# Three layer norms of a streaming encoder step: statistics during the residual linear, normalisation at the next linear's eviction

**Profile.** One profiled execution on the slowest core, in us unless ns is written; L12 is line 12 of the kernel. 1 busy time (PEld: TensorE's weight loads), 2 busy tenths in 40 slices (PEclk: granted clock), 3 DMA queues, 4 the chain that ended last, 5 costly groups with the idle time before them and its releaser, 6 DMA issues.

```text
span 3065.8 us, 50961 instructions
## 1 busy us (share of the span) xinstructions
PE 3009.2 (98%) x20530; PEld 2844.9 (93%) x20530; DVE 2033.1 (66%) x2355; ACT 409.6 (13%) x753; POOL 66.2 (2%) x60
## 2 busy tenths in 40 slices
PE   8999999999999999999999997999999999999998
PEld 7988877898979899999999996888899999999997
DVE  5869656767637766666666668745776666666665
ACT  1031111002020311000110004221121000011002
POOL 0000000010000000000000002000000000000000
PEclk9999999999999999999999999999999999999999
DMA  7546544673525455555555552543355555555542
GB/s 235 164 148 213 184 149 153 220 247 118 171 89 165 125 165 166 166 165 161 164 164 166 164 165 78 179 137 114 120 169 165 166 165 164 159 165 166 165 159 87
DMA packets 442154, 489.32 MB, mean 160 GB/s; under 512 B 23682, under 2 KB 399256, under 8 KB 440664
## 3 DMA queue, kind: packets, MB, share of 16 engines
q1 hardware_dynamic: 430784, 453.04, 47.1%
q0 software_dynamic: 4432, 18.15, 1.7%
q10 hardware_dynamic: 6836, 16.73, 1.6%
HBM read 476.47 MB, written 11.40 MB: 159 GB/s over the span
## 4 chain that ended last, share of the span: by engine, by line
PE 95%; DVE 2%; ACT 1%; DMA 0%; issue 0%; ACTq 0%; DVEq 0%
PE ps L249 26%; PE ps L251 25%; PE ps L250 25%; PE ps L428 4%; PE ps L430 4%; PE ps L429 4%; PE ps L494 1%; PE ps L784 1%; PE ps L808 1%; PE ps L468 1%; DVE X L1744 1%; PE ps L775 0%; DVE RS L1733 0%; PE ps L763 0%; DMA XIN<-in_x_sample 0%
## 5 line engine op out<-in xcount | busy, mean ns | idle before, releaser
L1439 DVE TENSOR_TENSOR WL<-RAW,WH 128x1024 fp32r<-128x1024 f32 x864 | 1082.5, 1253 | 29.6
L1437 DVE CAST WH<-RAW 128x1024 fp32r<-128x1024 f32 x864 | 598.7, 693 | 736.4 <-PE ps L251 653.6
L249 PE MATMUL ps<-XH,WH 128*128 128x288 f32 x3504 | 1038.4, 296 | 21.0 <-DVE XL L1444 10.7
L251 PE MATMUL ps<-XH,WL 128*128 128x288 f32 x3504 | 1035.6, 296 | 0.0
L250 PE MATMUL ps<-XL,WH 128*128 128x288 f32 x3504 | 1035.4, 295 | 0.0
L249 PEld LDWEIGHTS ps<-XH,WH 128*128 128x128 f32 x3504 | 659.0, 188 | 28.9 <-DVE XL L1444 15.3
L250 PEld LDWEIGHTS ps<-XL,WH 128*128 128x128 f32 x3504 | 659.6, 188 | 0.1
L251 PEld LDWEIGHTS ps<-XH,WL 128*128 128x128 f32 x3504 | 659.4, 188 | 0.0
L251 PE MATMUL ps<-HH,WL 128*128 128x288 f32 x2048 | 604.4, 295 | 0.0
L250 PE MATMUL ps<-HL,WH 128*128 128x288 f32 x2048 | 604.2, 295 | 0.0
L249 PE MATMUL ps<-HH,WH 128*128 128x288 f32 x2048 | 603.8, 295 | 0.0
(11 more groups left out here) (266 smaller groups left out, 1828.7 us busy)
## 6 DMA issues: line engine op xcount, KB each, us to landing
RAW<-in_mlp_up SPq DMA_DIRECT2D x256, 512.0 KB, 3.7
RAW<-in_mlp_down SPq DMA_DIRECT2D x256, 512.0 KB, 3.4
RAW<-in_xa_wk SPq DMA_DIRECT2D x64, 512.0 KB, 4.3
RAW<-in_xa_wv SPq DMA_DIRECT2D x64, 512.0 KB, 3.7
RAW<-in_xa_wq SPq DMA_DIRECT2D x64, 512.0 KB, 3.4
RAW<-in_xa_wo SPq DMA_DIRECT2D x64, 512.0 KB, 3.4
RAW<-in_w_in SPq DMA_DIRECT2D x44, 512.0 KB, 3.9
RAW<-in_w_out SPq DMA_DIRECT2D x32, 512.0 KB, 3.9
```

The lines of the kernel that those rows point to most:

```text
L249: nc.tensor.matmul(out, wh, xh, start=start, stop=False)
L251: return nc.tensor.matmul(out, wl, xh, start=False, stop=stop)
L1437: V.tensor_copy(WH[:, h, :], RAW[:, s, :]).then_inc(split_hi, 1)
L1439: V.tensor_tensor(WL[:, h, :], RAW[:, s, :], WH[:, h, :].bitcast(f32), ALU.subtract).then_inc(chunk_split, 1)
```

**Starting point.**

| quantity | value |
|---|---|
| median of 3 runs | 3068.19 us (3067.14 to 3070.39) |
| profiled execution | 3067.59 us, span 3065.8 us |
| TensorE busy | 3009.2 us (98%) |
| TensorE weight load busy | 2844.9 us (93%) |
| VectorE busy | 2033.1 us (66%) |
| ScalarE busy | 409.6 us (13%) |
| granted TensorE clock, mean | 0.996 |
| chain of waits, by engine | PE 95%, DVE 2%, ACT 1% |
| that chain enters the mean's matmuls (L468) of ln00, ln01, ln11 at | 728.23, 1005.62, 2196.00 us |
| and the first low part (L1739) of each norm at | 745.21, 1022.60, 2212.97 us |
| VectorE, 128x576 sum from PSUM (L1702) and 128x1152 subtraction (L1726) | 755 ns, 1349 ns |
| VectorE, 128x288 with two operands (L1739), reciprocal (L1733) | 515 ns, 1953 ns |
| ScalarE, 128x288 with bias (L1182) and KT copy (L1211) | 521 ns, 603 ns |
| TensorE, 288-column matmul with ones (L468), mean of one | 406 ns |

**Task.**

```python
def layer_norm(x, g, b):
    mu = jnp.mean(x, -1, keepdims=True)
    var = jnp.mean(jnp.square(x - mu), -1, keepdims=True)
    return (x - mu) * lax.rsqrt(var + LN_EPS) * g + b
...
for l in range(DEPTH):                       # DEPTH = 2
    mix = rec_attn_mixer(x, ...) if l % 2 == 0 else pool_mixer(x, ...)
    x = layer_norm(DN_ALPHA * x + mix, ln_g[l, 0], ln_b[l, 0])                      # ln00, ln10
    x = layer_norm(DN_ALPHA * x + cross_attention(x, ..., xa_wq[l], xa_wo[l]),
                   ln_g[l, 1], ln_b[l, 1])                                          # ln01, ln11
    x = layer_norm(DN_ALPHA * x + sq_relu_mlp(x, mlp_up[l], mlp_down[l]),
                   ln_g[l, 2], ln_b[l, 2])                                          # ln02, ln12
```

**Modification.** For ln00, ln01 and ln11, the mean of the first two tiles of X is taken early in the residual linear as a shift; every finished pair of tiles is shifted, squared, added up, scaled by the norm's gain g and split while the linear goes on, with ScalarE now casting the weight chunks of that linear. The next linear runs on g·(x - shift), with two more columns (g and the norm's b) behind the 288 rows, so its matmuls have 290 columns. Mean and variance are finished during its first block. Each eviction then multiplies by the inverse root, adds the mean term times the g column (VectorE) and adds the b column (ScalarE). X itself is normalised during that linear. The fixed parts of GpSimd's adding up and the extra matmuls of these norms go. Fori loops of the affected phases on VectorE and ScalarE are unrolled. The other three norms stay.

```diff
+NX = T + 2
...
+    XHX = sb("XHX", [P, NK, NX], lay["XH"], f32r)
+    XLX = sb("XLX", [P, NK, NX], lay["XL"], f32r)
+    XH, XL = XHX[:, :, 0:T], XLX[:, :, 0:T]
...
-        def chunk_mms(h, bank, rhs, first, final):
+        def chunk_mms(h, bank, rhs, first, final, width=T):
...
-                    mm = product(ps[:, bank + m, 0:T], WH[:, h, w], WL[:, h, w], xh, xl,
+                    mm = product(ps[:, bank + m, 0:width], WH[:, h, w], WL[:, h, w], xh, xl,
...
+        def residual_linear(name, ln, **given):
+
+            def shift(j):
+                if j == 5:
+                    pe.wait_ge(*reached(f"{name}_out0", 1))
+                    for t in range(2):
+                        last = nc.tensor.matmul(ps[:, 4, 0:T], ONES[:, :], X[:, t, :], start=t == 0, stop=t == 1)
+                    last.then_inc(sem(f"{ln}_c"), 1)
+
+            linear_body(name, 0, after=shift, **given)
...
+        def before_norm(name, ln, prior, source):
...
+            for b in range(2):
+                linear_body(name, 0, before=(f"{prior}_out", 4), blocks=(b,), ready=None if b else ready, source=source,
+                            width=NX)
+                if b == 0:
+                    pe.wait_ge(*reached(f"{ln}_fold", 2))
+                    nc.tensor.matmul(ps[:, 4, 0:T], ONES[:, :], DA[:, 0, :], start=True, stop=True)
+                    nc.tensor.matmul(ps[:, 5, 0:T], ONES[:, :], DB[:, 0, :], start=True, stop=True
+                                     ).then_inc(sem(f"{ln}_var"), 1)
...
-        residual_sums("wout")
-        variance("ln00")
+        residual_linear("wout", "ln00", before=("mem_out", 8), source=mixed)
...
+            if l == 0:
+                pe.wait_ge(*reached("wq0_q", 8))
             scores(0)
...
+        def cast(c):
+
+            act.wait_ge(load_sem[c % RAW_SLOTS], loaded_count(c))
+            act.wait_ge(chunk_used, c - SPLIT_SLOTS + 1)
+            A(WH[:, c % SPLIT_SLOTS, :], RAW[:, c % RAW_SLOTS, :], ACT.Copy).then_inc(split_hi, 1)
...
+        def scaled_rows(ln, l, s, g):
+
+            act.wait_ge(*reached(f"{ln}_rs", 3 + 2 * g))
+            for k in range(4 * g, 4 * g + 4):
+                A(X[:, k, :], X[:, k, :], ACT.Identity, scale=LNG(l, s, k), bias=LNB(l, s, k)
+                  ).then_inc(sem(f"{ln}_x"), 1)
...
+            if l == 0:
+                for p in range(8):
+                    act.wait_ge(*reached("wq0_z", p + 1))
+                    for m in range(2):
+                        last = A(QX[:, 2 * p + m, :], QX[:, 2 * p + m, :], ACT.Identity, bias=WGB[:, p % 2, m, 1:2])
+                    last.then_inc(sem("wq0_q"), 1)
+                    if p >= 4:
+                        scaled_rows("ln00", 0, 0, p - 4)
...
+        def residual_low(name, ln, l, s, high, low, prior=None):
...
+            for p in range(8):
+                c = c0 + 4 * p + AHEAD + 1
+                low_part(c)
+                if p >= 2:
+                    shifted(p - 1)
+                low_part(c + 1)
+                if p >= 2:
+                    lows(p - 1)
+                low_part(c + 2)
+                if p >= 2:
+                    added(p - 1)
...
+                mixed(p)
...
+                low_part(c + 3)
...
+        def statistics(ln):
+
+            dve.wait_ge(*reached(f"{ln}_var", 1))
+            chain(V.tensor_copy(MR[:, :], ps[:, 4, 0:T]))
+            chain(V.tensor_tensor(RS[:, :], MR[:, :], ps[:, 4, 0:T], ALU.mult))
+            V.tensor_tensor(RS[:, :], ps[:, 5, 0:T], RS[:, :], ALU.subtract).then_inc(sem(f"{ln}_fold"), 1)
+            dve.wait_ge(*reached(f"{ln}_root", 1))
+            V.reciprocal(RS[:, :], RS[:, :]).then_inc(sem(f"{ln}_rs"), 1)
...
+        def norm_rows(ln, g):
+
+            xg = X[:, 4 * g:4 * g + 4, :]
+            V.tensor_tensor(xg, xg, rows(RS[:, :], 4), ALU.mult).then_inc(sem(f"{ln}_rs"), 1)
+            dve.wait_ge(*reached(f"{ln}_rs", 3 + 2 * g))
+            V.tensor_tensor(xg, xg, rows(MR[:, :], 4), ALU.add).then_inc(sem(f"{ln}_rs"), 1)
+
+        def norm_out(name, p, out):
+
+            b = p % 2
+            dve.wait_ge(chunk_used, PHASES[name] + 4 * p + 4)
+            V.tensor_copy(WGB[:, b, :, :], ps[:, 2 * b:2 * b + 2, T:NX])
+            V.tensor_tensor(out, ps[:, 2 * b:2 * b + 2, 0:T], rows(RS[:, :], 2), ALU.mult
+                            ).then_inc(sem(f"{name}_out{b}"), 1)
+            dve.wait_ge(*reached(f"{name}_out{b}", p // 2 + 1))
+            for m in range(2):
+                last = V.scalar_tensor_tensor(out=out[:, m, :], in0=MR[:, :], scalar=WGB[:, b, m, 0:1],
+                                              in1=out[:, m, :], op0=ALU.mult, op1=ALU.add)
+            last.then_inc(sem(f"{name}_z"), 1)
...
+                        if j == 0 and p:
+                            if p == 1:
+                                statistics("ln00")
+                            else:
+                                dve.wait_ge(*reached("wq0_q", p - 1))
+                            norm_out("wq0", p - 1, QX[:, 2 * p - 2:2 * p, :])
+                        if j == 2 and p >= 4:
+                            norm_rows("ln00", p - 4)
+                split(c0, 32)
+                dve.wait_ge(*reached("wq0_q", 7))
+                norm_out("wq0", 7, QX[:, 14:16, :])
...
+                for i in range(8):
+                    for j in range(8):
+                        if i or j or half:
+                            split(c0, 8 * i + j + AHEAD)
+                        if j == 0 and i:
+                            evicted(2 * i - 1)
...
+                        if j == 4:
+                            if i == 0 and half == 0:
+                                statistics(f"ln{l}1")
+                            evicted(2 * i)
```

More of the change, by code:

```diff
@@ L152, in build @@
     XROWS = area("XROWS", [P, 512], 86016)
-    HH = area("HH", [P, 32, T], 0, f32r)
-    HL = area("HL", [P, 32, T], 36 * KB, f32r)
+    YHX = area("YHX", [P, NK, NX], 0, f32r)
+    YLX = area("YLX", [P, NK, NX], NK * NX * 4, f32r)
+    HH = sb("HH", [P, 32, T], lay["XH"], f32r)
+    HL = area("HL", [P, 32, T], 2 * NK * NX * 4, f32r)
     EXT = area("EXT", [P, NK, EW], 18432)
@@ L168, in build @@
     S = {}
-    KINDS = {
[L173 to L180, removed]
-    }
[L182 to L185, removed]
+    LN_LAST = dict(d=4, sq=4, fold=2, var=1, root=1, rs=1, t=NK)
+    LN_EARLY = dict(c=1, cb=2, d=8, sq=8, acc=7, fold=3, high=NK, low=9, var=1, root=1, rs=10, x=NK)
+    XA_COUNTS = dict(kin0=64, kin1=64, ktT=16, kt=16, s=5, sm=5, max=5, exp=5, p=5, t=5, pt=5, o=5,
+                     oh=5, ol=5, rows=1, rc=1, vin0=32, vin1=32, vs=16)
+    UP_COUNTS = dict(out0=8, out1=8, high0=8, high1=8, low0=8, low1=8)
+    KINDS = {
+        "ln": {"ln00": LN_EARLY, "ln01": LN_EARLY, "ln02": LN_LAST, "ln10": LN_LAST | dict(high=NK, low=8, x=NK),
+               "ln11": LN_EARLY, "ln12": LN_LAST | dict(x=NK)},
+        "xa": {"mla": dict(s=10, sm=10, max=10, exp=10, p=10, t=10, pt=10, o=10, oh=10, ol=10), "xa0": XA_COUNTS,
+               "xa1": XA_COUNTS},
+        "wq": {"wq0": dict(out0=4, out1=4, z=8, q=8), "wq1": dict(out0=4, out1=4)},
+        "wo": {f"{n}": dict(out0=4, out1=4) for n in ("wout", "wo0", "wo1")},
+        "up": {f"up{h}{l}": UP_COUNTS | dict(z=8 * 2) for l in range(2) for h in "ab"},
+        "down": {f"down{h}{l}": dict(out0=4, out1=4, sum=h == "b", acc=2 * (h == "b")) for l in range(2) for h in "ab"},
+    }
+    KIND_OF = {n: kind for kind, names in KINDS.items() for n in names}
     def sem(name):
@@ L199, in reached @@
         if which in KIND_OF:
-            names, per = KINDS[KIND_OF[which]]
-            before = sum((MLA_COUNTS.get(what, 0) if w == "mla" else per[what])
-                         for w in names[:names.index(which)] if (w, what) not in NOT_SIGNALLED)
+            names = list(KINDS[KIND_OF[which]].items())
+            before = sum(per.get(what, 0) for _, per in names[:[w for w, _ in names].index(which)])
         return sem(name), n + before
@@ L461, in rhs, with ready @@
                         return source(4 * q + k)
-                    chunk_mms((c0 + j) % SPLIT_SLOTS, 2 * b, rhs, q == 0, q == 3).then_inc(chunk_used, 1)
+                    chunk_mms((c0 + j) % SPLIT_SLOTS, 2 * b, rhs, q == 0, q == 3, width).then_inc(chunk_used, 1)
+                    if after:
+                        after(j)
+        def residual_linear(name, ln, **given):
[6 more added lines that the diff above has]
+            linear_body(name, 0, after=shift, **given)
+            given.pop("ready", None)
+            with pe.Fori(1, 4) as i:
+                linear_body(name, i, **given)
+        def before_norm(name, ln, prior, source):
+            def ready(k):
+                if k % 2 == 0:
+                    pe.wait_ge(*reached(f"{ln}_low", k // 2 + 2))
+            for b in range(2):
[6 more added lines that the diff above has]
+                                     ).then_inc(sem(f"{ln}_var"), 1)
         def sums(tiles, start, stop):
```

(193 more changed lines are left out.)

46 lines of the change are left out of this document (24 added, 22 removed).

**After the run.** New time over old: 0.9917, so faster.

| quantity | before | after |
|---|---|---|
| median | 3067.82 us (3067.14 to 3070.39, 4 runs) | 3043.03 us (3040.40 to 3045.41, 4 runs) |
| ratio, 95% interval | | 0.9917 (0.9900 to 0.9935) |
| profiled execution, its span | 3067.59 us, 3065.8 us | 3043.05 us, 3041.2 us |
| granted TensorE clock, mean | 0.996 | 0.993 |

A forecast was written before the change was run, and what follows sets the result against it. TensorE was taken to bound the kernel, busy 98% of the span. 54.4 - 3 - 6 - 6.5 - 2 = 37 us gained gave a forecast of 3031 us, range 3022 to 3046.

The forecast's parts named there:

- Direction: Whole kernel: faster by over 0.2%, chance 0.95; within it 0.02; slower 0.03.
- The stop that goes: TensorE's 18.1 us stop at ln00, likewise ln01 and ln11: nearly all hidden behind matmuls, about 54.4 us off the path.
- The matmuls with ones: At each changed norm: four added matmuls with ones, 0.25 us apart, costing about 3 us in all.
- Two more columns: In xa_wq and mlp_up: 6,912 matmuls widened by two columns, 0.9 ns each, costing 6 us.
- The later start of the scores: End of xa_wq: split, evictions, bias and scaling precede key copies; about 10 us instead of 3.4, costing 6.5 us.
- VectorE stalls: Second half of xa_wq, VectorE just at the limit: small stalls expected with three chunks ahead, costing 2 us.
- the sum itself: Whole kernel: 54.4 us saved less costs of 3, 6, 6.5 and 2 us, giving 37 us gained.

**Why the gain came, and why it was smaller than the forecast.**

**The main cause of the gain is that the linear after each of three norms no longer waits for the norm.** Before, TensorE left its stream of products for 18.1 us at ln00 and as long at the two others. After, the first product of xa_wq follows the last of w_out by 0.14 us, and it is the same at the other two. With only the wait for the sums put back ahead of the next linear, TensorE again stood still for 6.3 to 6.5 us at each norm, and the kernel took 3067.76 us against 3043.03: 24.7 us, as much as the whole net gain. This is the price of the wait together with the lower clock behind it (first products 0.24 us apart in place of 0.13 us). The rest of the 18 us went with the statistics gathered during the residual linear, which no run took back alone: with the wait put back the next linear started 8.4 us after the last matmul of w_out at ln00, not 18.

**Direction and range were right:** 3031 us was forecast, with a range of 3022 to 3046. The size was not: 37 us forecast, 24.8 us measured. The range held because it was wide towards the slow side, not because the two costs that were missing from the sum had been foreseen.

**Terms that were right, or nearly.** The stop that goes was put at 54.4 us for three norms; 0.14 us steps in place of 18.1 us confirm it. The matmuls with ones were put at 3 us, too low: in the trace a norm takes 0.76 us from the product stream for the early mean and 0.75 us for the two sums, 4.5 us for three norms. Two more columns, 6 us: the second half of mlp_up, where the matmuls changed in nothing but their width and the tiles they read, lasted 205.57 us in place of 204.19 us; 1.4 us for each 64 chunks makes 6.2 us for all 288. The later start of the scores, 6.5 us: 10.28 less 3.41 us is 6.9 us. Most of it is order in the queues: with the eviction ahead of the next weight split on VectorE, and the last four scalings of X behind the key copies on ScalarE, the scores began 3.9 us earlier and the kernel took 3036.25 us against 3043.03.

**A term too many: VectorE stalls, 2 us.** VectorE was put at its limit in the second half of xa_wq. The trace after shows TensorE waiting for nothing before any 290-column matmul of xa_wq, and in mlp_up only 1.35 us at the start of each layer's second half, as before the change (1.34 us). Three chunks split ahead were enough.

**The step that failed is the sum itself, by two terms it lacked.** The first is the clock in the attention behind xa_wq. The forecast counted the longer wait for the scores but not what idle TensorE does to the work behind it. The granted clock fell to 0.50 and the attention took 55.07 us from its first scores to the first product of xa_wo, against 50.87 us before: 4.2 us. With the idle time filled by seven matmuls of constants the clock stayed at 1.00, the same stretch took 50.50 us, and the kernel 3038.97 us. Of the 4.2 us, 2.9 us are the first scores (8.46 us against 5.54), and these belong to the idle time. Another 1.6 us are the last products of the sample, where the clock fell once more (3.58 us against 1.95); the kernel before has such a drop too, in its layer 1 (2.89 us), so that this part may be chance and not the change.

The second is 8.3 us ahead of the changed code. 2.4 us of it had gathered before the memory stage began at 185.79 us (188.19 us after); this part was 1.1 to 3.0 us in the traces of the six experiments, so it is in part a matter of the execution, and no cause was isolated. The other 5.9 us fell in the memory stage and the work woven into it, where 24 matmuls of 512 columns took 5.55 us in place of 5.44 us. No instruction there was changed; the change only moved tiles in SBUF. Moving the tiles alone, in the kernel before, gave 5.54 us too, and a stage as long (446.75 us against 446.74 us in the kernel after and 440.83 us before): the slower step comes from the places. The places alone did not make that kernel slower, though (3064.59 us against 3067.75), because the linears on XH and XL ran faster in it; with XH and XL rows of 290 this second effect is not seen. Which address matters is not settled: with the streamed weights back on whole KB the 24 matmuls still took 5.55 us.

With these terms the sum closes within a microsecond: 54.4 - 4.5 - 6.2 - 6.9 - 4.2 - 8.3 is 24.3 us. It is a sum over one trace of each kernel, and leaves out small terms that nearly cancel: 0.2 us more for the first product behind each group of ones (1.3 us in all), and 0.86 us a norm of slow first products that went with the old stop (2.6 us).

**What to carry to other kernels.**

When TensorE streams without gaps, a norm between two linears can be taken off the path by running the next linear on unnormalised input and correcting at the eviction; what is saved is read from the stop of the stream, and what is paid is the width (1.4 us per 64 chunks here) and the end of the chain, where the correction is no longer hidden. So look at the last eviction: its order in each engine's queue was worth 6.8 us here (3036.25 us against 3043.03), of which the traces tie 5.1 us to the order and its clock. When a gap is lengthened, price the work behind it at the lower clock too; and when a tile grows, compare untouched stages for their step per matmul.

**What the runs showed of the hardware that had not been expected.**

Places of tiles in SBUF move TensorE's pace by a few ns a matmul: 226.7 ns (5.44 us over 24) against 231 ns with 512 streamed columns, and in the linears on XH and XL the other way, 102.96 us against 102.18 us for the 768 matmuls of xa_wq in layer 1. The Trainium skill, page "TensorE: Matmul & The Clock Gate", section "Wait — 56ns, not 53.3ns?", gives the step of back-to-back matmuls at full clock as the columns over 2.4 GHz and about 2.5 ns, which would be an estimate of 216 ns for 512 columns. This stage was slower in either place, by 11 and 15 ns; here the measurement decides.

The same wait is not always followed by the same clock: behind 2.14 us of waiting, the same 16 matmuls took from 1.95 to 3.60 us in the eight traces of these kernels, and in the kernel before 1.95 us in one layer and 2.89 us in the other.

One float32 matmul of constants in the program is two instructions in the trace: 14 showed as 28, lasting 12.2 us, or 0.87 us for each of the 14.
